# A chain of two transformer blocks on one core: how the second experts' routing, pair order and last slabs, and the mLSTM gate product, are laid out

**Trace summary.** One profiled execution on the slowest core, in us unless ns is written; L12 is line 12 of the kernel. 1 busy time (PEld: TensorE's weight loads), 2 busy tenths in 40 slices (PEclk: granted clock), 3 DMA queues, 4 the chain that ended last, 5 costly groups with the idle time before them and its releaser, 6 DMA issues. The chain is left out here.

```text
span 1446.4 us, 14998 instructions
## 1 busy us (share of the span) xinstructions
PE 1345.5 (93%) x5974; PEld 763.2 (53%) x5974; DVE 489.7 (34%) x1042; ACT 260.8 (18%) x535; POOL 115.4 (8%) x102
## 2 busy tenths in 40 slices
PE   7977879999999999999999999969999989898896
PEld 6743455436576647775458888643433333333332
DVE  2843352432256325518412122142232222112122
ACT  2232222111221312122114330021010000000001
POOL 0300000000344124420000000000000000000000
PEclk9998979999999999999999999999999999999998
DMA  9729185996130213022123333387999999999993
GB/s 390 269 108 408 58 357 224 384 420 275 58 116 1 117 58 117 0 117 85 68 80 117 116 117 116 116 348 309 423 427 427 426 427 427 427 427 427 427 425 143
DMA packets 27913, 353.81 MB, mean 245 GB/s; under 512 B 3356, under 2 KB 3868, under 8 KB 5312
## 3 DMA queue, kind: packets, MB, share of 16 engines
q1 hardware_dynamic: 27840, 352.78, 59.5%
HBM read 351.72 MB, written 1.05 MB: 244 GB/s over the span
## 5 line engine op out<-in xcount | busy, mean ns | idle before, releaser
L808 PE MATMUL bank<-zone,ring 128*128 128x256 f32 (+1 forms) x896 | 250.1, 440 | 1.6 <-ACT zone L2381 0.8
L808 PEld LDWEIGHTS bank<-zone,ring 128*128 128x128 f32 x896 | 169.8, 190 | 80.0 <-issue 62.9
L1501 PE MATMUL bank<-ring,zone 128*64 128x512 f32 x512 | 119.6, 623 | 19.7 <-issue 9.9
L1501 PE MATMUL bank<-zone 128*64 128x512 f32 x512 | 116.4, 609 | 14.3 <-issue 11.8
L814 PE MATMUL bank<-ring,zone 128*128 128x512 f32 x224 | 99.2, 604 | 0.0
L1501 PEld LDWEIGHTS bank<-ring,zone 128*64 128x64 f32 x512 | 41.1, 143 | 92.4 <-issue 84.3
L2282 DVE TENSOR_TENSOR zone<-zone,bank 128x512 f32<-128x512 f32 x16 | 11.0, 688 | 232.0 <-PE bank L1501 232.0
L1501 PEld LDWEIGHTS bank<-zone 128*64 128x64 f32 x512 | 39.7, 140 | 85.3 <-issue 82.5
L1394 PE MATMUL bank<-zone,ring 128*128 128x256 f32 x384 | 84.2, 379 | 0.0
L1394 PEld LDWEIGHTS bank<-zone,ring 128*128 128x128 f32 x384 | 72.4, 190 | 9.6
L814 PEld LDWEIGHTS bank<-ring,zone 128*128 128x128 f32 x224 | 43.0, 194 | 54.1 <-issue 54.0
(11 more groups left out here) (404 smaller groups left out, 1616.3 us busy)
## 6 DMA issues: line engine op xcount, KB each, us to landing
ring<-w_in_dram SPq DMA_DIRECT2D x24, 2048.0 KB, 8.3
ring<-w_gate_dram SPq DMA_DIRECT2D x16, 2048.0 KB, 24.2
ring<-w_up_dram SPq DMA_DIRECT2D x16, 2048.0 KB, 23.7
zone<-w_gate_dram SPq DMA_DIRECT2D x16, 2048.0 KB, 25.0
ring<-w_down_dram SPq DMA_DIRECT2D x16, 2048.0 KB, 25.5
zone<-w_up_dram SPq DMA_DIRECT2D x16, 2048.0 KB, 26.7
zone<-w_down_dram SPq DMA_DIRECT2D x14, 2048.0 KB, 26.3
ring<-w_gate_up_dram SPq DMA_DIRECT2D x10, 2048.0 KB, 11.6
```

Source lines behind the costliest of these rows:

```text
L808: m = e.matmul(banks[b][:, 0:n], w[:, k, j * P:(j + 1) * P], rhs(k), start=(k == 0), stop=(k == KD - 1))
L1501: m = e.matmul(banks[n][cs, :], moe.hgp[q % 2][:, k, cs], w[c][:, k, :], start=(k == 0), stop=(k == KD - 1), tile_position=(0, c * SLOTS))
```

**Old kernel.**

| | us |
|---|---|
| median of 3 runs | 1445.3 (1444.57 to 1450.2) |
| profiled execution, its own time | 1448.23 |
| span of that execution | 1446.4 |
| TensorE busy | 1345.5 (93%) |
| VectorE busy | 489.7 (34%) |
| ScalarE busy | 260.8 (18%) |

**Reference program.**

```python
def hier_moe_2(h, w_group, b_group, w_router, b_router, w_gate, w_up, w_down):
    ...
    g_logits = (tok @ w_group + b_group).astype(jnp.float32)
    g_idx = jnp.argmax(g_logits, axis=-1)
    g_w = jnp.max(jax.nn.softmax(g_logits, axis=-1), axis=-1, keepdims=True)
    e_logits = (tok @ w_router + b_router).astype(jnp.float32).reshape(n_tok, N_GROUPS, EXPERTS_PER_GROUP_2)
    e_logits = e_logits[jnp.arange(n_tok), g_idx]
    top_v, top_i = lax.top_k(e_logits, TOP_K)
    top_w = jax.nn.softmax(top_v, axis=-1) * g_w
    ...
    for e in range(N_EXPERTS_2):          # 32 experts of 1024 x 512, 1024 x 512, 512 x 1024
        a = jax.nn.silu(tok @ w_gate[e]) * (tok @ w_up[e])
        out = out + combine[:, e:e + 1] * (a @ w_down[e])
```

**Modification.**

- The mLSTM gates: their 16 columns, laid out in 32, are multiplied in four column tiles at once (blocks `k` and `k + 4` of the channels in tile `k % 4`), ScalarE copies the four partial sums to `if_parts`, and one more product folds them with `add_if` in the order of rows that the old product had. The fold stands behind the first head's `mq` projection.
- Routing of both sets of experts: TensorE adds up the counts of the two token tiles, and VectorE reads them from the bank; the slots of the first and second choice are worked out together (`slots_by_unit`).
- The first gather: the first experts' second half goes to another bank; in the second experts VectorE moves six of the eight blocks and ScalarE two, from three banks. The registers of a window are loaded ahead of its waits.
- The pairs of the second experts: TensorE runs gate, the whole scatter of the pair before, up, transposes, down. VectorE adds the scattered rows ahead of the activation.
- The last pair's up slabs are loaded in halves, as the down slabs were before, and the product waits for the second half in its middle.
- At the end, the square root of a token tile follows its own sum of squares.

```diff
@@ -450,7 +455,7 @@
     slot_in = [signal(f"slot_in{i}") for i in range(RING + 2)]
     slot1_in = [signal(f"slot1_in{i}") for i in range(RING_MOE)]
     slot2_in = [signal(f"slot2_in{i}") for i in range(RING_MOE)]
-    last_in = [signal(f"last_in{c}") for c in range(2)]
+    last_in = {(what, c): signal(f"last_{what}{c}_in") for what in "ud" for c in range(2)}
     x_in = [signal("x_in0"), signal("x_in1")]
     ctx_in = signal("ctx_in")
     cols_in, cols_late_in, params_in, mask_in, block2_in, out_done = (signal(n) for n in ("cols_in", "cols_late_in", "params_in", "mask_in", "block2_in", "out_done"))
...
@@ -500,9 +505,15 @@
     TURN_BANKS = {"lat": (3, 4, 6, 7)}
     FIRST_FF = (1, 5, 0, 2)
 
-    def turned_rows_bank(u, half):
-
-        return 6 if (u, half) == (0, 1) else 5
+    ROWS_BY_SCALAR = (6, 4)
+
+    def turned_rows_bank(u, k):
+
+        return 5 if u or k < 4 else 6 + (k >= 6)
+
+    def first_rows_bank(q, half):
+
+        return 6 if (q, half) == (0, 1) else 5
 
     def channels(tag, k):
         return (channels_a if k in BY_SCALAR[tag] else channels_v).at(tag, k)
...
@@ -773,19 +784,21 @@
 
 
         freed = freed[-4:] + [x2.at(NT - 1, 1)] * 4
-        for what, q, c in PLAN2[:-2]:
+        weights2 = {"g": moe2.wg, "u": moe2.wu, "d": moe2.wd}
+        for what, q, c in PLAN2[:-4]:
             e_, k = 2 * q + c, SLOT2_OF[what, q, c]
             s.wait_ge(*freed.pop(0))
-            s.dma_start(slots2[k], {"g": moe2.wg, "u": moe2.wu, "d": moe2.wd}[what][e_]).then_inc(*slot2_in[k].mark(what, q, c, n=16))
+            s.dma_start(slots2[k], weights2[what][e_]).then_inc(*slot2_in[k].mark(what, q, c, n=16))
             freed.append(down_mm.at("moe2", q) if what == "d" else up_mm.at("moe2", q, "gu".index(what)))
         last = N_PAIRS2 - 1
-        for event in freed[0:2]:
-            s.wait_ge(*event)
-        for half in range(2):
-            part = slice(half * SLOT // 2, (half + 1) * SLOT // 2)
-            for c in range(2):
-                k = SLOT2_OF["d", last, c]
-                s.dma_start(slots2[k][:, part], moe2.wd[2 * last + c][:, part]).then_inc(*(last_in[c] if half else slot2_in[k]).mark("d", last, c, n=16))
+        for what in "ud":
+            for half in range(2):
+                part = slice(half * SLOT // 2, (half + 1) * SLOT // 2)
+                for c in range(2):
+                    if half == 0:
+                        s.wait_ge(*freed.pop(0))
+                    k = SLOT2_OF[what, last, c]
+                    s.dma_start(slots2[k][:, part], weights2[what][2 * last + c][:, part]).then_inc(*(last_in[what, c] if half else slot2_in[k]).mark(what, last, c, n=16))
         sync_spill(s, moe2)
 
         for t in range(NT):
...
@@ -1061,7 +1074,9 @@
             take_bank(1)
             e.matmul(banks[1][:, 0:2 * n], Call("before"), chosen, start=True, stop=False)
             e.matmul(banks[1][:, n:2 * n], ones, chosen[:, 0:n], start=False, stop=True)
-            e.matmul(banks[1][:, 2 * n:4 * n], ones, chosen, start=True, stop=True).then_inc(*rank_mm.mark(tag))
+            for t in range(NT):
+                m = e.matmul(banks[1][:, 2 * n:3 * n], ones, chosen[:, t * n:(t + 1) * n], start=(t == 0), stop=(t == NT - 1))
+            m.then_inc(*rank_mm.mark(tag))
             bank_left[1] = [over_known.at(tag)]
 
         def first_experts(moe):
...
@@ -1070,13 +1085,14 @@
                 e.wait_ge(*selected.at("moe1", q))
                 if q == 0:
                     e.wait_ge(*route_rows.at("moe1", NT - 1))
-                take_bank(5)
+                b = first_rows_bank(q, half)
+                take_bank(b)
                 for kk in range(4):
                     k = half * 4 + kk
                     for t in range(NT):
-                        m = e.matmul(banks[5][:, kk * P:(kk + 1) * P], moe.hx[:, t * D + k * P:t * D + (k + 1) * P], moe.sel[q % 2][:, t, :], start=(t == 0), stop=(t == NT - 1))
+                        m = e.matmul(banks[b][:, kk * P:(kk + 1) * P], moe.hx[:, t * D + k * P:t * D + (k + 1) * P], moe.sel[q % 2][:, t, :], start=(t == 0), stop=(t == NT - 1))
                 m.then_inc(*gather_mm.mark("moe1", q, half))
-                bank_left[5] = [(gathered_v if half else gathered_a).at("moe1", q)]
+                bank_left[b] = [(gathered_v if half else gathered_a).at("moe1", q)]
 
             def turn_back(q):
                 e.wait_ge(*wselected.at("moe1", q))
...
@@ -1314,9 +1330,10 @@
         take_bank(4)
         e.wait_ge(*wif_out.at(3))
         for k in range(KD):
-            m = e.matmul(banks[4], w_if[:, k, :], h_all(k), start=(k == 0), stop=(k == KD - 1))
-        m.then_inc(*if_mm.mark())
-        bank_left[4] = [if_out.at(1)]
+            c = k % 4
+            m = e.matmul(banks[4][32 * c:32 * (c + 1), :], w_if32[:, k, :], h_all(k), start=(k < 4), stop=(k >= 4), tile_position=(0, 32 * c))
+        m.then_inc(*if_mm.mark("parts"))
+        bank_left[4] = [if_out.at("parts")]
         finish_gla(1)
 
         for name in ("mq", "mk"):
...
@@ -1328,6 +1345,11 @@
                 both = name == "mk"
                 mm_channels(chunk(name), h, h_all if both else h_lat, 2 * T if both else T, b).then_inc(*ml_proj.mark(name, h))
                 bank_left[b] = [ml_raw.at(name, h)]
+                if (name, h) == ("mq", 0):
+                    e.wait_ge(*if_out.at("parts"))
+                    take_bank(5)
+                    e.matmul(banks[5], add_if, if_parts, start=True, stop=True).then_inc(*if_mm.mark())
+                    bank_left[5] = [if_out.at(1)]
         e.wait_ge(*rows_out.at())
         take_bank(2)
         for qo in range(2):
...
@@ -1470,14 +1492,14 @@
                 e.wait_ge(*selected.at("moe2", u))
                 if u == 0:
                     e.wait_ge(*route_rows.at("moe2", NT - 1))
-                b = turned_rows_bank(u, half)
-                take_bank(b)
-                for kk in range(4):
-                    k = half * 4 + kk
+                ks = range(half * 4, half * 4 + 4)
+                take_bank(*sorted({turned_rows_bank(u, k) for k in ks}))
+                for k in ks:
+                    b = turned_rows_bank(u, k)
                     for t in range(NT):
-                        m = e.matmul(banks[b][:, kk * P:(kk + 1) * P], moe.hx[:, t * D + k * P:t * D + (k + 1) * P], moe.sel[u % 2][:, t, :], start=(t == 0), stop=(t == NT - 1))
+                        m = e.matmul(banks[b][:, k % 4 * P:(k % 4 + 1) * P], moe.hx[:, t * D + k * P:t * D + (k + 1) * P], moe.sel[u % 2][:, t, :], start=(t == 0), stop=(t == NT - 1))
+                    bank_left[b] = [(gathered_a if k >= ROWS_BY_SCALAR[u > 0] else gathered_v).at("moe2", u)]
                 m.then_inc(*gather_mm.mark("moe2", u, half))
-                bank_left[b] = [(gathered_a if half else gathered_v).at("moe2", u)]
 
             def turn_back(q):
                 e.wait_ge(*wselected.at("moe2", q))
...
@@ -1487,20 +1509,23 @@
                 m.then_inc(*sel_turned.mark("moe2", q))
                 bank_left[5] = [sel_T.at("moe2", q)]
 
-            def gate_up(q):
+            def gate_up(q, n):
+
+                what = "gu"[n]
                 e.wait_ge(*windowed.at(q))
-                for n, what in enumerate("gu"):
-                    ks = [SLOT2_OF[what, q, c] for c in range(2)]
+                ks = [SLOT2_OF[what, q, c] for c in range(2)]
+                for c in range(2):
+                    e.wait_ge(*slot2_in[ks[c]].at(what, q, c))
+                take_bank(n)
+                w = [as_k(slots2[k_], nf) for k_ in ks]
+                for k in range(KD):
                     for c in range(2):
-                        e.wait_ge(*slot2_in[ks[c]].at(what, q, c))
-                    take_bank(n)
-                    w = [as_k(slots2[k_], nf) for k_ in ks]
-                    for k in range(KD):
-                        for c in range(2):
-                            cs = slice(c * SLOTS, (c + 1) * SLOTS)
-                            m = e.matmul(banks[n][cs, :], moe.hgp[q % 2][:, k, cs], w[c][:, k, :], start=(k == 0), stop=(k == KD - 1), tile_position=(0, c * SLOTS))
-                    m.then_inc(*up_mm.mark("moe2", q, n))
-                    bank_left[n] = [act_out.at("moe2", q)] if n else [silu_out.at("moe2", q)]
+                        if (what, q, k) == ("u", N_PAIRS2 - 1, KD // 2):
+                            e.wait_ge(*last_in["u", c].at("u", q, c))
+                        cs = slice(c * SLOTS, (c + 1) * SLOTS)
+                        m = e.matmul(banks[n][cs, :], moe.hgp[q % 2][:, k, cs], w[c][:, k, :], start=(k == 0), stop=(k == KD - 1), tile_position=(0, c * SLOTS))
+                m.then_inc(*up_mm.mark("moe2", q, n))
+                bank_left[n] = [act_out.at("moe2", q)] if n else [silu_out.at("moe2", q)]
 
             def turn_act(q):
                 e.wait_ge(*act_out.at("moe2", q))
...
@@ -1540,18 +1565,17 @@
             gather(0, 0), gather(0, 1)
             for q in range(N_PAIRS2):
```

(94 more changed lines are left out.)

**Forecast.** TensorE was taken as the bound until about 940 us, the weight stream in the second experts. Terms 4.2 + 2.8 + 0.8 + 2.0 + 1.0 = 10.8 us less gave 1434.5 us, 8 in 10 between 1430.5 and 1439.5.

**Effect.** New time over old: 0.9958, so close to no change.

The changed kernel took 1439.7 us (median of 11 runs, 1435.8 to 1445.8) beside 1445.6 us for the kernel before (median of 11 runs on the same chips). The ratio is 0.9958, with a 95% interval of 0.9942 to 0.9975: 5.9 us less, 0.4%. The profiled execution of the changed kernel was its fastest run (1435.77 us, span 1434.0 us) and that of the kernel before was slower than its median (1448.23 us, span 1446.4 us).

The account below looks back on a forecast made before the run.

Parts of the forecast that it names:

- The gate product: mLSTM gates: four column tiles at 1.8 us plus 0.9 us fold instead of 7.0 us, 4.2 us less.
- What happens between pairs is worth nothing until the last one: Second experts: the weight stream bounds, 29.5 us a pair against 25.3 to 28.9 us of TensorE work.
- the strongest way to the other side: Second experts' pairs: scatter delays up slabs 3.6 us per pair, stream runs dry; about 1450 us, slower given 0.02.
- The last pair: Second experts' end: scatter fills the wait for up slabs, so down starts at 1423.9, 2.0 us less.
- Routing and first gather of the second experts: Fewer VectorE steps give 1.0 us, two evictions and earlier register loads about 1.8 us; together 2.8 us.
- Routing of the first experts: First experts: the routing change should give about 0.8 us.
- The square roots: Kernel's end: earlier square root for token tile 0 lets the last output multiply begin about 1.0 us sooner.

**Why the prediction was wrong in size, and where.**

The direction was right and the size was not. The forecast was 10.8 us less (1434.5 us, in a range of 1430.5 to 1439.5 us, with 0.86 on faster by over 0.5%). The kernel took 1439.7 us beside 1445.6 us, 5.9 us or 0.4% less: above the range, if only by 0.2 us, and within the 0.5% that had been given 0.12.

**The main cause of the outcome.** The largest term of the forecast, 4.2 us for the faster gate product of the mLSTM, gave nothing: it became a wait of TensorE for a bank that ScalarE empties too late. With only ScalarE's copies moved ahead the kernel took 1435.2 us (ratio 0.9926, 0.9901 to 0.9952, which overlaps with the change as made). The new order of the second experts' pairs, expected to cost nothing until the last pair, slowed the weight stream (the transfers of the 96 slabs) in the first pairs and lengthened the work of all but the first pair. With both put right, while all else of the change stayed, the kernel took 1428.6 us: ratio 0.9868 (0.9853 to 0.9883), against 0.9958 (0.9942 to 0.9975) for the change as made. What was left of the change's gain lies, by the traces, at about 2 us each in the routing of the second experts and in the first experts' first gather, and at less elsewhere.

**The gate product, forecast to give 4.2 us "all on TensorE's path": this step failed.** The price of the product was right: 1.92 us for the tiles (forecast 1.8 us) and 1.02 us for the fold (0.9 us), instead of 7.03 us. (7.03 less 1.8 and 0.9 is 4.3 us, not 4.2.) I had only asked whether the chain over the gate rows would be later, not who else stands behind that chain; and it was later, by 1.1 us: ScalarE began it 11.0 us after the start of the gate product instead of 9.9 us. ScalarE empties the bank of the first `mq` head (`mq`: the projection for the mLSTM's queries) after that chain, and TensorE needs the bank for the third `mq` product. Before, two `mq` products ran beside the chain and covered it. The change put one of them ahead of the fold, so only one was left. TensorE waited 4.32 us, and the mean granted clock of the 20 us from the gate product's start was 0.91 of full (0.84 to 0.92 in the four traces with this wait, 1.00 in the four without it). With the old gate product put back the time was the same (ratio 0.9953, 0.9935 to 0.9971). With ScalarE's copies moved ahead of and into the chain, the stretch from the gate product to the first `mv` product (the projection for the values) fell from 56.5 to 50.2 us and the run from 1439.7 to 1435.2 us. With the old gate product that stretch takes 54.2 us, so the tiles do give 4.0 us once nothing waits behind them.

ScalarE does its work in program order here, as the Trainium skill says under "PSUM — Partial Sum Buffer", section "Engine vs sequencer instructions": the queues of ScalarE, VectorE and GpSimd are strict FIFO. By that rule a copy whose input has long been ready waits for all that stands ahead of it, and the trace agrees: the product was done before 634 us, its copy began at 642.01 us. Two table loads stand in that chain at 1.28 us each; the Trainium skill gives about 1283 ns for one under "ScalarE: Activation LUTs", section "What ACT_TABLE_LOAD costs", and the trace agrees.

**"What happens between pairs is worth nothing until the last one": wrong in the first pairs.** In the kernel before, TensorE was ahead of the stream there by only 0.6 us a pair: 28.9 us of its work against 29.5 us of stream. The new order puts the whole scatter between gate and up, and nothing is left to fill the hand-overs (from the up product to the transposes, and from these to down). This takes 1.9 us more a pair while rows are still gathered (30.9 us) and 2.2 us more afterwards (27.6 us against 25.3 us). So in the second and third pairs the stream waited for TensorE and fell from 427 to 413 GB/s. With the old order put back it was 0.2 to 2.8 us shorter from its first refill to the last gate slabs, 1.2 to 1.3 us between the means. I had named this as the strongest way to the other side and priced it at 16 us; from the fourth pair on a pair fits under the stream again.

**The last pair, forecast at 2.0 us: near in size by luck, wrong in cause.** In the two profiled executions it took 20.2 us from gate to down instead of 22.3 us. But 1.6 of these 2.1 us are the clock of one execution: the up product of the kernel before took 8.70 us there instead of 7.09 us. With the old order and whole slabs, as before, but at full clock, the pair took 20.4 us, of which 2.18 us waiting for the slabs; and in two other traces of the new order with halves it took 21.9 us. I credited the scatter with filling the wait for the up slabs, and their loading in halves removes it by itself: with halves and the old order the pair took 18.0 us. The new order thus gives 2.2 us of the halves' gain of 2.4 us back. That the scatter fills the wait as well shows in the pairs before, whose slabs are whole: in the changed kernel no up product waits, and TensorE waits ahead of gate instead (1.5 to 2.3 us before three of the last pairs). The new order with whole slabs in the last pair was not run. The scatter took 3.96 us, where the forecast had 3.6 us. From the first refill to the end of the span the new order takes 461.6 to 464.4 us in four traces and the old one with halves 457.7 and 459.4 us: 4.5 us between the means, part of it clock. By the runs it is 0.9932 against 0.9958, 3.8 us, with overlapping intervals.

**Routing and first gather of the second experts, forecast at 2.8 us:** 2.2 us in the two first traces: 0.7 us up to the start of the gather (forecast 1.0 us) and 1.5 us from there to the first gate product (1.8 us). The whole took 21.9 to 23.6 us in the seven traces with the change against 24.1 us in one without it, the longer ones at a lower granted clock. Mechanism right, size somewhat too large.

**Routing of the first experts, forecast at 0.8 us.** The trace of the change starts its first gate product 4.7 us sooner after the transposes. No earlier order of experts is behind it: the first weight load is issued 16.4 us after these transposes in both kernels. With the second bank taken away the start came 2.1 us later, so that much is the bank, and then the weights hold the product (1.05 us). Of the rest, 2.5 us, 1.7 us is the clock of one execution: with one bank at full clock the second half of that gather took 2.02 us, and in the kernel before 3.75 us. By the run times the bank alone can't be told from nothing (0.9963 against 0.9958).

**The square roots, forecast at 1.0 us:** from the last down product to the last output multiply 15.2 us in all seven traces with the change instead of 15.9 us, 0.7 us.

**What stays open.** Both corrections together gave 11.1 us by the medians, where the stretches of the traces add up to 6.3 us for the gates and 4.5 us for the order. That fits, but alone the two gave 4.5 and 2.2 us by the medians, less than the sum, and the four runs of the kernel with both do not settle whether they add up exactly. That kernel lies some 17 us below the kernel before, more than the 10.8 us forecast for the whole; in its trace 3.6 us of this stand ahead of the gate product, and were not taken apart. The 5.9 us of the change were not divided among its gains by run times, each of which lies within the noise of a run (1435.8 to 1445.8 us for one and the same kernel); the routing and the square roots were not put back alone.

**What to carry to other kernels.**

Before counting a shorter product as gained, follow every engine that empties the next banks: list what its program does between the new event and the copy that frees the bank. Here a chain of five small steps on ScalarE (4.5 us) held TensorE back for 4.32 us as soon as the products that used to cover it were shortened or moved ahead. Here pieces of independent work were worth more in the hand-overs (multiply, transpose, copy) than in a place where TensorE had something to do anyway: 18.0 us against 20.2 us in the last pair. And "bound by the stream" must be asked pair by pair: here 0.6 us of margin was all that the first pairs had, and a reordering that lengthened them by 1.9 us used it up. A difference between two single traces has to be cleared of the clock before it is called a gain: 1.6 of the 2.1 us of the last pair were clock.

**What was not expected of the hardware.**

A wait cost more than its length. After 4.32 us of standstill the next seven records took 0.39 us each instead of 0.23 us, the granted clock was 0.50 (1.2 GHz) for 3.4 us from 0.7 us after the wait, and the stretch became 6.3 us shorter when the wait was taken away. A like thing shows at the last pair, where products after a wait for slabs took 8.70 us (before, 2.55 us of wait) or 8.78 us (mq banks emptied first, 1.79 us of wait) instead of 7.09 us; but the same product took 7.09 us after 2.18 us of waiting when the up slabs were loaded whole in the old order. A wait alone thus does not decide it, and what does was not found out.
